# The causal convolution's taps moved from TensorE to ScalarE and VectorE in a hybrid encoder layer

## The edit

The 48 diagonal matmuls of a tile and the diagonal weights go. ScalarE reads each `xbc` group twice from PSUM: once for the bf16 copy, as before, and once for tap 3 with the bias into an fp32 buffer of six blocks in SBUF. VectorE adds taps 0 to 2 in three dependent steps per block, and ScalarE applies SiLU six blocks later. VectorE's order changes with it: the convolution's blocks come between the steps of tile t's second norm, ahead of the pooling windows. GpSimd no longer builds the 48 diagonal weights at the start.

```diff
@@ -136,7 +136,7 @@
     fnwb = sb("fnwb", [128, 1024])
     dtbb = sb("dtbb", [128, 16])
     Ab = sb("Ab", [128, 16])
-    diag = sb("diag", [128, 48, 128], BF16)
+    acc = sb("acc", [128, 6, 512])
     diagD = sb("diagD", [128, 8, 128], BF16)
     corr = sb("corr", [128, 4, 16])
     cT = sb("cT", [128, 8, 6])
@@ -353,19 +353,6 @@
                                    rhs=wv[:, kc, :], start=kc == 0, stop=kc == 7)
             group_end(key, ins)
 
-        def conv(t, m):
-            L = t.L
-            XBC = XBC_p if t.isp else XBC_s
-            q.wait_ge(s("xbc_hist"), t.t + 1)
-            q.wait_ge(s("ev_act"), evd["xbc", t.t, m])
-            key = ("conv", t.t, m)
-            pt = group(key, "act")
-            out = pt[:, 0:t.T].rearrange("p (s l) -> p s l", s=t.S) if t.S > 1 else pt[:, 0:t.T]
-            for k in range(4):
-                src = XBC[:, m, :, k:k + L] if t.S > 1 else XBC[:, m, 0, k:k + L]
-                ins = e.matmul(out, lhsT=diag[:, k * 12 + m, :], rhs=src, start=k == 0, stop=k == 3)
-            group_end(key, ins)
-
         def pool_map(t, w, i):
             g, m2 = i // 2, i % 2
             q.wait_ge(s("pooled"), 4 * t.t + g + 1)
@@ -377,13 +364,10 @@
                                rhs=pooled[:, g, k2, 0:t.T], start=k2 == 0, stop=k2 == 1)
             group_end(key, ins)
 
-        def conv_pool(t):
-            for m in range(4):
-                conv(t, m)
+        def pool_all(t):
             j, w = slab("poolw", 0)
-            for m in range(4, 12):
-                conv(t, m)
-                pool_map(t, w, m - 4)
+            for m in range(8):
+                pool_map(t, w, m)
             slab_end(j, None)
 
         def out_T(key, i):
@@ -464,7 +448,7 @@
                 e.matmul(pt[:, 32:48], lhsT=ones_f[0:Q, :], rhs=a_t[0:Q, b, :], start=True,
                          stop=True).then_inc(s("acs"), 1)
                 pt = bank(xb.take(q, ("xT", gb), s("xdt"), gb + 1)).bitcast(BF16)
-                q.wait_ge(s("ev_act"), evd["conv", t.t, 11])
+                q.wait_ge(s("conv"), 12 * t.t + 12)
                 for kc in range(8):
                     ins = e.transpose(out=pt[0:Q, kc * 128:(kc + 1) * 128], in_=XC[:, kc, c0:c1],
                                       identity=ident_b[:, :])
@@ -574,7 +558,7 @@
         norm_T(tiles[0], 0, 0)
         norm_T(tiles[0], 0, 1)
         in_proj(tiles[0], None)
-        conv_pool(tiles[0])
+        pool_all(tiles[0])
         for u in range(80):
             for p, b in pieces_at(tiles[0], u):
                 piece(tiles[0], p, b)
@@ -590,7 +574,7 @@
                 in_proj(nxt, t)
                 if nxt.last:
                     hist_out(nxt)
-                conv_pool(nxt)
+                pool_all(nxt)
             else:
                 norm_T(t, 1, 0)
             slab_at["mlp", t.t] = len(slabs)
@@ -665,7 +649,14 @@
                 src = pt[:, 0:t.T].rearrange("p (s l) -> p s l", s=t.S)
                 if t.last:
                     e.activation(out=xlast[:, m, 0:t.S, :], in_=src[:, :, L - 3:L], func=AF.Identity)
-                e.activation(out=XBC[:, m, :, 3:3 + L], in_=src, func=AF.Identity).then_inc(s("ev_act"), 1)
+                e.activation(out=XBC[:, m, :, 3:3 + L], in_=src, func=AF.Identity)
+                if m >= 6:
+                    conv(t, m - 6)
+
+                q.wait_ge(s("conv"), 12 * t.t + m - 5)
+                e.activation(out=acc[:, m % 6, 0:t.T], in_=pt[:, 0:t.T], func=AF.Identity,
+                             bias=vecs[:, V_CB + m:V_CB + m + 1],
+                             scale=vecs[:, V_CW + 36 + m:V_CW + 37 + m]).then_inc(s("ev_act"), 1)
                 if prev is not None:
                     if m in (0, 1, 2, 3) and m < prev.NB:
                         stats(prev, 1, m)
@@ -679,19 +670,17 @@
                 if t.last:
                     e.activation(out=ulast[:, m, 0:t.S, :], in_=src[:, :, L - 15:L], func=AF.Identity)
                 e.activation(out=U[:, m, :, 15:15 + L], in_=src, func=AF.Identity).then_inc(s("ev_act"), 1)
+                if m < 6:
+                    conv(t, m + 6)
             for n in range(2):
                 for b in range(4):
                     pt = dense_in(("z", t.t, n, b))
                     e.activation(out=zs[0:Q, b, n * 512:(n + 1) * 512], in_=pt[0:Q, :],
                                  func=AF.Silu).then_inc(s("ev_act"), 1)
 
-        def conv(t):
-            if t.last:
-                hist_out(t)
-            for m in range(12):
-                pt = dense_in(("conv", t.t, m))
-                e.activation(out=XC[:, m, 0:t.T], in_=pt[:, 0:t.T], func=AF.Silu,
-                             bias=vecs[:, V_CB + m:V_CB + m + 1]).then_inc(s("ev_act"), 1)
+        def conv(t, m):
+            q.wait_ge(s("conv_taps"), 12 * t.t + m + 1)
+            e.activation(out=XC[:, m, 0:t.T], in_=acc[:, m % 6, 0:t.T], func=AF.Silu).then_inc(s("conv"), 1)
 
         def dt(t):
             Q = t.Q
@@ -868,7 +857,6 @@
             stats(tiles[0], 0, 2 * p + 1)
             h_evict(tiles[0], 0, p)
         in_proj(tiles[0], None)
-        conv(tiles[0])
         dt(tiles[0])
         for u in range(80):
             for p, b in pieces_at(tiles[0], u):
@@ -879,7 +867,8 @@
             nxt2 = tiles[t.t + 2] if t.t + 2 < NT else None
             if nxt is not None:
                 in_proj(nxt, t)
-                conv(nxt)
+                if nxt.last:
+                    hist_out(nxt)
                 dt(nxt)
             else:
                 stats(t, 1, 0)
@@ -955,6 +944,18 @@
                                        in0=cur[:, :, 15:W], scalar=1.0 / w, in1=U[:, 2 * g + k2, :, 15:W],
                                        op0=ALU.mult, op1=ALU.subtract).then_inc(s("win_mean" if k2 == 0 else "pooled"), 1)
 
+        def conv(t, m):
+
+            XBC = XBC_p if t.isp else XBC_s
+            q.wait_ge(s("xbc_hist"), t.t + 1)
+            q.wait_ge(s("ev_act"), evd["xbc", t.t, m])
+            av = acc[:, m % 6, 0:t.T].rearrange("p (s l) -> p s l", s=t.S)
+            for k in range(3):
+                q.wait_ge(s("conv_step"), 2 * (12 * t.t + m) + k)
+                e.scalar_tensor_tensor(out=av, in0=XBC[:, m, :, k:k + t.L],
+                                       scalar=vecs[:, V_CW + k * 12 + m:V_CW + k * 12 + m + 1], in1=av, op0=ALU.mult,
+                                       op1=ALU.add).then_inc(s("conv_step" if k < 2 else "conv_taps"), 1)
+
         def dt_bias(t):
             Q = t.Q
             pt = dense_in(("dt", t.t, 0))
@@ -1109,15 +1110,21 @@
             if u - 1 in NORM_AT and (t.isp or NORM_AT[u - 1] == 0):
                 h_evict(t, 0, NORM_AT[u - 1])
 
-        def norm2(t):
-            for p in range(2):
-                for b in (2 * p, 2 * p + 1):
-                    if b < t.NB:
-                        xnorm(t, 1, b)
-                if 2 * p < t.NB:
-                    h_evict(t, 1, p)
-
-        def mixer_in(t):
+        def mixer_in(t, prev):
+
+            if prev is not None:
+                xnorm(prev, 1, 0)
+                if prev.NB == 4:
+                    xnorm(prev, 1, 1)
+            for m in range(12):
+                if prev is not None and prev.NB == 4:
+                    if m == 2:
+                        h_evict(prev, 1, 0)
+                        xnorm(prev, 1, 2)
+                        xnorm(prev, 1, 3)
+                    if m == 5:
+                        h_evict(prev, 1, 1)
+                conv(t, m)
             for g in range(4):
                 windows(t, g)
             dt_bias(t)
@@ -1168,7 +1175,7 @@
             xnorm(tiles[0], 0, 2 * p)
             xnorm(tiles[0], 0, 2 * p + 1)
             h_evict(tiles[0], 0, p)
-        mixer_in(tiles[0])
+        mixer_in(tiles[0], None)
         for u in range(80):
             for p, b in pieces_at(tiles[0], u):
                 piece(tiles[0], p, b)
@@ -1177,9 +1184,11 @@
             nxt = tiles[t.t + 1] if t.t + 1 < NT else None
             nxt2 = tiles[t.t + 2] if t.t + 2 < NT else None
             wout(t)
-            norm2(t)
             if nxt is not None:
-                mixer_in(nxt)
+                mixer_in(nxt, t)
+            else:
+                xnorm(t, 1, 0)
+                h_evict(t, 1, 0)
             mlp(t, nxt, nxt2)
 
 
@@ -1213,9 +1222,6 @@
         q.wait_ge(s("vec_load"), 16)
         e.tensor_copy(out=ident_b[:, :], in_=ident_f[:, :])
         e.tensor_copy(out=mask_gt_b[:, :], in_=mask_gt[:, :])
-        for j in range(48):
-            e.tensor_scalar(out=diag[:, j, :], in0=ident_f[:, :], scalar1=vecs[:, V_CW + j:V_CW + j + 1],
-                            scalar2=None, op0=ALU.mult)
         for j in range(8):
             ins = e.tensor_scalar(out=diagD[:, j, :], in0=ident_f[:, :], scalar1=vecs[:, V_DSK + j:V_DSK + j + 1],
                                   scalar2=None, op0=ALU.mult)
```

## The program it belongs to

```python
def causal_conv(xbc, hist, conv_w, conv_b):          # width 4, depthwise, 1,536 channels
    L = xbc.shape[1]
    full = jnp.concatenate([hist, xbc], axis=1)
    out = conv_b
    for k in range(SSD_CONV):
        out = out + conv_w[k] * full[:, k:k + L]
    return jax.nn.silu(out), full[:, -(SSD_CONV - 1):]

# one layer, shortened
h = rms_norm(x, norm_mix_w) * (1.0 + sc1) + sh1
u, z, xbc, dt_raw = jnp.split(h @ w_in, ...)         # 1024, 1024, 1536, 16 columns
ya = pool_mixer(u, ...)                              # trailing windows 2/4/8/16, then a linear map per group
yb = ssd_mixer(z, xbc, dt_raw, ...)                  # causal_conv first, then the chunked scan
x = x + g1 * (jnp.concatenate([ya, yb], axis=-1) @ w_out)
h = rms_norm(x, norm_ffn_w) * (1.0 + sc2) + sh2
x = x + g2 * (jnp.square(jax.nn.relu(h @ w_ff1 + b_ff1)) @ w_ff2 + b_ff2)
```

## Baseline

| | |
|---|---|
| median of 3 runs (lowest to highest) | 4641.03 us (4639.7 to 4647.16) |
| the profiled execution's own time, and its span | 4631.08 us, 4629.5 us |
| TensorE matmuls (PE) busy | 3890.1 us (84%) |
| VectorE (DVE) busy | 2011.7 us (43%) |
| ScalarE (ACT) busy | 1689.1 us (36%) |
| GpSimd (POOL) busy | 1015.1 us (22%) |
| L366, the diagonal matmuls, 816 of them | 193.8 us busy |
| L1297, GpSimd's addition of a bias row to the residual, 65 of them | 152.6 us busy, 2347 ns each |
| chain that ended last, by engine | PE 75%, DMA 7%, DVE 5%, ACT 5% |

### Its profile

How to read it: one execution, slowest core, us unless ns; L and a number is a source line. 1 busy time by engine, 2 the same in 40 slices (tenths; PEclk the granted TensorE clock), 3 DMA queues, 4 the chain that set the end, 5 groups by cost and what they waited for, 6 DMA issues and landing times.

```text
span 4629.5 us, 65591 instructions; the slowest of 8 cores (4593.5 to 4629.5 us)
## 1 busy us (share of the span) xinstructions
PE 3890.1 (84%) x21416; PEld 1849.9 (40%) x21416; DVE 2011.7 (43%) x2927; ACT 1689.1 (36%) x3565; POOL 1015.1 (22%) x827
## 2 busy tenths in 40 slices
PE   0447598989989898989898998989898989899696
PEld 0013243434444343434344443434343434444343
DVE  0015354544544454545454454544454545444342
ACT  0013242534434343534253343434342524343332
POOL 4002130312213040313131221303130313113020
PEclk9777799999999999999999999999999999999797
DMA  9864434444343434343443434443434444343446
GB/s 132 171 220 88 132 123 149 141 139 141 114 166 135 159 123 161 133 144 124 145 150 126 163 117 164 142 155 128 151 124 150 139 140 144 133 139 112 140 163 225
DMA packets 176882, 664.94 MB, mean 144 GB/s; under 512 B 20454, under 2 KB 26982, under 8 KB 173686
## 3 DMA queue, kind: packets, MB, share of 16 engines
q1 hardware_dynamic: 174780, 633.98, 40.6%
q0 software_dynamic: 1776, 26.77, 4.6%
HBM read 647.83 MB, written 66.35 MB: 154 GB/s over the span
## 4 chain that ended last, share of the span: by engine, by line
PE 75%; DMA 7%; DVE 5%; ACT 5%; issue 4%; another core or an unknown queue 3%; SPq 1%; DVEq 0%; ACTq 0%
PE ps L314 30%; PE ps L560 19%; PE ps L527 8%; PE ps L341 5%; PE ps L366 4%; DMA sb_ring<-wout_b 3%; DVE ps L1055 2%; PE ps L276 2%; PE ps L296 1%; DMA sb_G<-w_ada_r 1%; PE ps L428 1%; PE ps L376 1%; DMA sb_xst<-xp 1%; ACT sb_xn L815 1%
## 5 line engine op out<-in xcount | busy, mean ns | idle before, releaser
L314 PE MATMUL ps<-sb_hTt,sb_ring 128*128 128x512 bf16 (+1 forms) x7072 | 1517.9, 371 | 50.0 <-ACT sb_G L668 25.4
L560 PE MATMUL ps<-sb_ring,sb_G 128*128 128x512 bf16 (+1 forms) x4160 | 970.9, 386 | 46.4 <-DVE sb_xres L1063 42.2
L314 PEld LDWEIGHTS ps<-sb_hTt,sb_ring 128*128 128x128 bf16 x7072 | 662.3, 99 | 810.2 <-issue 72.9
L527 PE MATMUL ps<-sb_ring,sb_catT 128*128 128x512 bf16 (+1 forms) x2080 | 500.5, 401 | 227.3 <-DMA sb_ring<-wout_b 208.7
L560 PEld LDWEIGHTS ps<-sb_ring,sb_G 128*128 128x128 bf16 (+1 forms) x4160 | 403.3, 99 | 533.5 <-issue 99.6
L1311 POOL TENSOR_TENSOR sb_G<-sb_G 128x512 bf16<-128x512 bf16 (+1 forms) x272 | 277.5, 1021 | 968.6 <-ACT sb_G L839 936.5
L839 ACT ACTIVATE sb_G<-ps,sb_vecs 128x512 bf16<-128x512 f32 (+1 forms) x544 | 347.5, 661 | 235.2 <-PE ps L314 231.1
L527 PEld LDWEIGHTS ps<-sb_ring,sb_catT 128*128 128x128 bf16 (+1 forms) x2080 | 207.6, 102 | 517.3 <-issue 316.2
L1297 POOL TENSOR_TENSOR sb_xres<-sb_xres,sb_gbb 128x1024 f32<-128x1024 f32 (+1 forms) x65 | 152.6, 2347 | 913.8 <-DVE sb_xn L902 855.0
L1091 DVE TENSOR_TENSOR sb_G<-sb_G 128x512 bf16<-128x512 bf16 (+1 forms) x272 | 202.7, 745 | 342.0 <-ACT sb_G L839 342.0
L668 ACT ACTIVATE sb_G<-ps 128x512 bf16<-128x512 f32 (+1 forms) x204 | 112.9, 582 | 557.7 <-PE ps L314 557.5
(11 more groups left out here) (137 smaller groups left out, 3994.4 us busy)
## 6 DMA issues: line engine op xcount, KB each, us to landing
sb_ring<-wff_b SPq DMA_DIRECT2D x544, 512.0 KB, 3.7
sb_ring<-win_b SPq DMA_DIRECT2D x238, 512.0 KB, 3.5
sb_ring<-wout_b SPq DMA_DIRECT2D x136, 512.0 KB, 8.3
sb_xst<-xp SPq DMA_DIRECT2D x64, 512.0 KB, 4.1
sb_xres<-xp SPq DMA_DIRECT2D x64, 512.0 KB, 5.3
y_p<-sb_xres SPq DMA_DIRECT2D x64, 512.0 KB, 5.9
sb_G<-w_ada_r SPq DMA_DIRECT2D x12, 2048.0 KB, 10.2
wff_b<-wff_r POOLq DMA_DIRECT2D x32, 512.0 KB, 42.9
```

Source lines behind the costliest of these rows:

```text
L314: ins = e.matmul(pt[:, 0:t.T], lhsT=wv[:, kc, jj * 128:(jj + 1) * 128], rhs=h[:, kc, 0:t.T], start=kc == 0, stop=kc == 7)
L527: ins = e.matmul(pt[0:t.RQ, :], lhsT=catT[:, kc, b * 128:b * 128 + t.RQ], rhs=wv[:, k4, :], start=kc == 0, stop=kc == 15)
L560: ins = e.matmul(pt[0:t.RQ, :], lhsT=aT[:, kc, b * 128:b * 128 + t.RQ], rhs=wv[:, k4, :], start=kc == 0, stop=kc == 31)
```

## Measured

Run time went up by 1.6%.

The changed kernel is slower: it took 4717.74 and 4719.04 us, 1.0163 of the kernel before (95% interval 1.0134 to 1.0193), which makes 4641.03 x 1.0163 = 4717 us.

What follows compares the result with a forecast made beforehand. VectorE's chain to a_t was to bound the stage: 3.5 us lost a tile plus 1 to 2 us of hold-ups, about 4.8 us over 15 tiles, 72 us, with small start and sample-tile terms: 4708 us, range 4662 to 4752.

Steps and rivals of the forecast that it cites:

- That VectorE and not ScalarE would end the stage: Between output projection and MLP: ScalarE's two further passes per block slow the xbc groups, but VectorE ends later.
- The sum along VectorE's chain: From input projection's start, norm steps, taps, evictions, windows and dt bias bring a_t near 72.5 us; before, 69.1 us.
- the hold-up: VectorE steps with both operands in SBUF are sometimes held up, GpSimd's residual additions falling among taps: 1 to 2 us.
- the `dt` bias with the eight pooling evictions: On VectorE after the pooling windows, just before a_t: 6.7 us a tile.
- What the removal was worth: 48 diagonal matmuls off TensorE: about 10.4 us a tile, 165 us over 16 tiles if nothing took their place.
- From one tile to the kernel: The sample tile's loss in the stage before the MLP, about 4.8 us, over 15 tiles: 72 us.
- taps at half the price: Strongest way to faster: bf16 taps at about half price, VectorE ending near 63 us, about 4565 us; chance faster 0.09.
- the diagonal weights no longer built at the start: At the kernel's start, not building these weights gives a little time back; no size given.
- the forecast's terms for the norm steps: On VectorE: two norm steps end near 8.7 us, before the taps; two more take 2.3 us, before the windows.

## Review

### Why the prediction was right, and where its terms were off

**The main cause.** Between a tile's output projection and its MLP, VectorE's serial work now ends last. 36 tap steps went in front of the pooling windows; they take 28.6 us when nothing disturbs them (36 x 0.795) and 34.6 us as the kernel runs, because three of them wait for GpSimd's addition of the bias row to the residual. Before, VectorE had stood idle for 8 us there and TensorE had worked through. This stage, from the first matmul of the input projection to the first of the scan, grew from 69.4 to 76.3 us in one and the same tile (from 1561.77 us before, 1578.21 after), and the kernel took 1.0163 of its former time (1.0134 to 1.0193), about 4717 us against a forecast of 4708. With only one of the three taps of each block kept on VectorE, and everything else as changed, the stage took 65.4 us and the kernel 4577 to 4584 us, less than before the change. Whether the same steps in another order on VectorE, the `dt` bias ahead of the windows for one, would end the stage sooner was not tried.

**That VectorE and not ScalarE would end the stage: right.** TensorE's waits for ScalarE's extra pass over each `xbc` group (tap 3 and the bias) add up to 102 us in the changed kernel's page, but they lie earlier in the stage, and TensorE then waits for VectorE all the same. With that pass left out the kernel still took 4710 to 4714 us.

**The sum along VectorE's chain: right in its result, by two errors that met.** The forecast was 72.5 us for `a_t` counted from the start of the input projection, plus 1 to 2 us for steps held up by GpSimd; the trace has 75.4 (1653.77 - 1578.37). The mis-sized term is the hold-up: the taps lost 6.0 us and not 1 to 2. A tap reads both of its tensor operands from SBUF, and while GpSimd adds a 128x1024 fp32 row it takes 2.7 us in place of 0.76, ending some 0.6 us after GpSimd has ended. With GpSimd's addition cut to 8 columns, the same 36 taps ran 5.9 us shorter a tile, `a_t` came 4.9 us earlier (the other 1.0 us was then spent waiting for ScalarE's statistics of a norm step) and the kernel took 4649 to 4665 us, 53 to 69 less; with the whole addition moved behind the windows they were as short, and the kernel took 1.0079 of the time before. So the hold-up made half or more of the loss. The Trainium skill says this in "GPSIMD Engine Reference", section "1. Specifications": GpSimd's SBUF interfaces are shared with VectorE, with contention for VectorE instructions in a 2-port performance mode or with two SBUF inputs. These traces agree for the taps, with two SBUF inputs, and add that the pooling evictions, whose input is PSUM, kept their 5.83 us beside the same additions. The other error ran the opposite way: without the hold-up `a_t` came at 70.5 us, 2 us earlier than the 72.5 summed, so that 70.5 and the 4.9 make the 75.4. The taps went 0.795 us apart and not 0.81, which is 0.5 us, and the `dt` bias with the eight pooling evictions took 6.0 us and not 6.7, since eight evictions in a row overlap and go 0.73 us apart (5.83 / 8), not 0.81. The forecast's own terms add up to 72.3 and not 72.5; the rest is 0.1 to 0.2 us in each of several terms.

**What the removal was worth: over-sized.** The forecast set 10.4 us of matmuls a tile, 165 us in all, as the gain if nothing took their place. With 36 of the 48 gone from the kernel before and nothing put in, 7.8 us by count, the stage fell by 5.6 us and the kernel took 4545 to 4562 us, some 80 to 95 us less than before: on the timeline ScalarE's twelve evictions of 0.69 us then set the pace. This did not change the sign, since VectorE ends later still.

**From one tile to the kernel: a little too much.** The forecast took the loss of one tile 15 times. 15 tiles at 6.9 us would be 104 us, but the spans differ by 88 and the times by 77. Over the 15 prompt tiles the stage takes 70.4 us on average before and 76.4 after, which is 6.0 us a tile, 90 us in all. The tile of the 69.4 us is not the mean, because the last tile of each stream already took 76.1 us before (the stages from 2061.45 and 4075.31 us; 76.2 and 76.8 us after). There ScalarE, before it went on with the convolution's evictions, waited for the DMAs that write the histories out, and TensorE waited for ScalarE. ScalarE's timeline of the first, then TensorE's:

```profile
2118.10 0.85 ACT L709 ACTIVATE sb_ytm<-ps 3x384 f32<-3x384 f32 x2 [2.19 <-DMA npool_p<-sb_ytm]
2120.93 0.85 ACT L709 ACTIVATE sb_ytm<-ps 3x384 f32<-3x384 f32 x2 [1.98 <-DMA nconv_p<-sb_ytm]
```

```profile
2122.49 1.31 PE L366 MATMUL ps<-sb_G,sb_diag 128*128 128x512 bf16 x4 [2.48 <-ACT sb_G L693]
```

**What was held to be able to turn it: taps at half the price.** They read bf16, and took 0.75 to 0.77 us undisturbed, a little more than the 0.69 to 0.71 us of the windows' steps. Nor did the diagonal weights no longer built at the start give anything back: the first tile's `dt` matmuls start at 389.0 us against 388.3.

### What to carry to other kernels

Before work is moved to a less busy engine, find the stage it goes to and add up that engine's serial chain there: VectorE was busy 43% of the time over the kernel and for 37.0 of the 69.4 us of this stage, yet 36 steps of 0.8 us made it the last to end, because only 8 us of its idle time lay in one piece ahead of the windows. Then lay the timeline of GpSimd beside the place: here VectorE's steps that read their operands from SBUF stopped under GpSimd's additions, and the evictions from PSUM didn't. And take the gain of removed matmuls from what is next in line in the stage, here ScalarE's evictions, and not from their count.

### What the hardware showed that was not expected

The hold-up works both ways: GpSimd's addition of a 128x1024 fp32 row took 2.35 us in the kernel before and 2.72 us on average in the changed one, where taps lie beside it.

It isn't the taps' alone either, nor only that of steps with two tensor operands. A norm step has one, and it took 0.75 us by itself in the kernel before:

```profile
1566.23 0.75 DVE L902 TENSOR_SCALAR sb_xn<-sb_xres,sb_ss 128x1024 bf16<-128x1024 f32 x1 [1.08 <-ACT sb_ss L628]
```

The next one, which the earlier trace rows has with 1.54 us, began at 1568.49 us under an addition of GpSimd's that ran from 1567.13 to 1569.48, and ended 0.55 us after it, as the long taps do. So the forecast's terms for the norm steps already held such hold-ups, and its term for GpSimd left most of the taps' out.

TensorE's granted clock fell twice in the stage, though it had been 1.00 throughout the same stage before. By stretches of the changed kernel (us; busy us and number of instructions of PE, PEld, DVE, ACT and POOL; granted clock; DMA share; GB/s):

```profile
1622.00:1632.00 10.00, 7.29 (x28) 2.75 (x28) 8.84 (x14) 3.53 (x7) 0.49 (x1) 0.83 0.26 91
1632.00:1640.30 8.30, 8.30 (x45) 3.82 (x44) 7.26 (x11) 3.37 (x6) 0.00 (x0) 1.00 0.44 151
1640.30:1648.04 7.74, 2.13 (x40) 1.19 (x36) 6.80 (x12) 0.67 (x2) 0.00 (x0) 0.90 0.24 68
1648.04:1652.46 4.42, 4.42 (x11) 1.45 (x12) 4.42 (x7) 1.82 (x3) 0.00 (x0) 0.50 0.01 2
1652.46:1655.73 3.27, 3.27 (x24) 2.00 (x22) 1.31 (x3) 0.77 (x3) 0.00 (x0) 0.86 0.48 160
```

In the first stretch TensorE had twice waited 1.35 us for ScalarE. After 5.6 us without a matmul the pooling maps ran at 0.50, that is 1.2 of 2.4 GHz, and 0.44 us apart. `a_t` was ready at 1653.77 us, but TensorE, still in its MLP's first group, came to it only at 1654.53. Over the 15 prompt tiles the scan begins 0.59 us after `a_t` on average, against 0.14 before, so about half a microsecond a tile is what the lower clock can have added to VectorE's wait; no run takes it apart.
